# Attention and pooling decoder layer on eight cores: block 0's second value halves in step 3, another order of work on VectorE, and four weight loads for the fold

**Profile.** One profiled execution on the slowest core, in us unless ns is written; L12 is line 12 of the kernel. 1 busy time (PEld: TensorE's weight loads), 2 busy tenths in 40 slices (PEclk: granted clock), 3 DMA queues, 4 the chain that ended last, 5 costly groups with the idle time before them and its releaser, 6 DMA issues.

```text
span 1262.6 us, 29348 instructions; the slowest of 8 cores (1260.8 to 1262.6 us)
## 1 busy us (share of the span) xinstructions
PE 1226.6 (97%) x10528; PEld 648.4 (51%) x10528; DVE 797.3 (63%) x1349; ACT 746.5 (59%) x1250; POOL 387.4 (31%) x355
## 2 busy tenths in 40 slices
PE   5999999999999999999999999999999999999996
PEld 4454545546544454644644455464554445455463
DVE  3658576393496848458268685827528786664845
ACT  1555666648555564765754655576665556666483
POOL 5233150420516043050161605015024341603202
PEclk9999999999999999999999999999999999999998
DMA  9965233070060606125033330603304242340401
GB/s 202 194 138 132 46 84 93 2 175 4 19 158 18 158 2 142 36 40 137 2 79 98 68 109 19 158 3 84 93 3 117 60 113 64 77 100 2 124 12 68
DMA packets 28076, 102.00 MB, mean 81 GB/s; under 512 B 3232, under 2 KB 3488, under 8 KB 27168
## 3 DMA queue, kind: packets, MB, share of 16 engines
q1 hardware_dynamic: 21744, 77.08, 20.5%
q0 software_dynamic: 5904, 22.74, 12.5%
q10 hardware_dynamic: 288, 0.30, 0.1%
HBM read 89.30 MB, written 33.55 MB: 97 GB/s over the span
## 4 chain that ended last, share of the span: by engine, by line
PE 85%; ACT 8%; DVE 3%; issue 2%; DMA 1%; ACTq 0%; DVEq 0%; SPq 0%
PE ps L444 20%; PE pb L444 17%; PE ps L540 9%; PE ps L523 9%; PE pb L523 9%; ACT pT L810 7%; PE pb L590 5%; PE pb L481 4%; PE ps L481 2%; PE pb L654 2%; DMA Vaug<-w_ut 1%; PE pb L448 1%; PE pb L475 1%; PE ps L475 1%; PE pb L471 1%
## 5 line engine op out<-in xcount | busy, mean ns | idle before, releaser
L810 ACT ACTIVATE pT<-ps 128x1024 bf16<-128x1024 f32 x272 | 275.0, 1024 | 41.9 <-PE ps L540 25.1
L444 PE MATMUL ps<-xT,w_in_bf 128*128 128x512 bf16 x1264 | 287.9, 379 | 0.0
L444 PE MATMUL pb<-xT,w_in_bf 128*128 128x512 bf16 x1040 | 244.3, 381 | 0.9 <-DVE w_in_bf L897 0.9
L444 PEld LDWEIGHTS ps<-xT,w_in_bf 128*128 128x128 bf16 x1264 | 121.8, 98 | 138.8 <-issue 1.0
L381 POOL TENSOR_SCALAR_AFFINE_SELECT pT<-pT 128x256 bf16<-128x256 bf16 x32 | 14.6, 456 | 541.5 <-ACT pT L810 541.5
L540 PE MATMUL ps<-qn,Kn 64*128 64x512 bf16 (+3 forms) x1280 | 165.8, 345 | 4.8 <-ACT pT L810 4.8
L444 PEld LDWEIGHTS pb<-xT,w_in_bf 128*128 128x128 bf16 x1040 | 100.2, 98 | 120.5 <-issue 6.0
L590 PEld LDWEIGHTS pb<-Vaug,pT 64*128 64x128 bf16 x3584 | 124.6, 94 | 40.4 <-issue 4.9
L1075 DVE RECIPROCAL rs<-pb 128x4 f32<-128x4 f32 x64 | 11.5, 179 | 208.4 <-PE pb L590 105.1
L590 PE MATMUL pb<-Vaug,pT 64*128 64x129 bf16 x3584 | 142.2, 217 | 0.0
L523 PE MATMUL pb<-w_out_bf,yT 128*128 128x512 bf16 x512 | 120.4, 379 | 0.0
(11 more groups left out here) (131 smaller groups left out, 1788.4 us busy)
## 6 DMA issues: line engine op xcount, KB each, us to landing
xres<-x SPq DMA_DIRECT2D x64, 512.0 KB, 8.5
out<-xres SPq DMA_DIRECT2D x63, 512.0 KB, 4.3
xT<-x_tr POOLq DMA_DIRECT2D x32, 512.0 KB, 10.9
scrX<-positions SPq DMA_DIRECT2D x15, 256.0 KB, 9.2
w_in_bf<-w_in POOLq DMA_DIRECT2D x5, 512.0 KB, 29.0
Vaug<-w_ut SPq DMA_DIRECT2D x2, 1024.0 KB, 13.2
w_out_bf<-w_out POOLq DMA_DIRECT2D x1, 2048.0 KB, 66.4
xres<-w_uq SPq DMA_DIRECT2D x1, 1536.0 KB, 14.9
```

The source lines that it names most:

```text
L444: m = pe.matmul(banks[bank], lhsT=w_in_bf[:, ORDER[i], kc, :], rhs=xT[:, n % 2, kc, :], start=(kc == 0), stop=(kc == 7))
L810: act.activation(out=pT[:, t % RINGED, :], in_=scores[(t + 1) % 2][:], func=AF.Exp, scale=SCALE).then_inc(a_exp, 1)
```

**Old kernel.**

| | before |
|---|---|
| median of the timed runs | 1263.38 us |
| the profiled execution's own time | 1263.62 us |
| span of its slowest core (core 3) | 1262.6 us |
| spans of all cores | 1260.8 to 1262.6 us |
| TensorE matmul busy | 1226.6 us (97%) |
| VectorE busy | 797.3 us (63%) |
| ScalarE busy | 746.5 us (59%) |
| GpSimd busy | 387.4 us (31%) |
| chain that ended last | TensorE 85%, ScalarE 8%, VectorE 3%, issue 2%, DMA 1% |

**Computes.**

```python
h = x @ w_in
x_q, x_kv, k_rope_raw, gate_a, u_pool, gate_b = jnp.split(h, splits, axis=-1)
# mixer A: low-rank q and kv, rope, causal softmax attention, 4 heads
q = (rms_norm(x_q, q_norm_g) @ w_uq)        # heads of 128 + 64 (rope)
kv = (rms_norm(x_kv, kv_norm_g) @ w_ukv)    # keys 128, values 128 per head
s = (qn . k_nope + qr . k_rope) * scale
o = softmax(where(mask, s, neg)) @ v
y_a = o * silu(gate_a)
# mixer B: trailing means over 2/4/8/16 tokens minus the token, per-group linear
pooled = means - u_pool
y_b = (pooled @ pool_w) * pool_scale * silu(gate_b)
mix = concat([y_a, y_b]) @ w_out
x = layer_norm(2 ** 0.25 * x + mix, ln_g, ln_b)
```

**Patch.** There are three parts. The fold's weights come in four loads of 512 KB instead of two of 1 MB, each with its own semaphore, and the fold waits for one at every second piece. In groups with tg above 0, the second value halves of block 0 are done in step 3, behind a new p_pv wait, and no longer in step 4; the count of p_pv (`grouped`) goes up by one from step 3. On VectorE, groups with tg = 0 make window 0 (the one of width 2) after the first pair's `on` and no longer before it, and their four pool gates after the second pair's `on`.

```diff
 def grouped(n, t):
-    return t - 2 + (1 if n % NTG and t >= x + 2 else 0) + (1 if t >= x + 6 else 0)
+    return t - 2 + (1 if n % NTG and t >= 3 else 0) + (1 if n % NTG and t >= x + 2 else 0) + (1 if t >= x + 6 else 0)
...
-        stg_ut = Vaug_flat[:, 0:8192].bitcast(F32).rearrange("p (h g d) -> p h g d", h=2, g=4)
+        stg_ut = Vaug_flat[:, 0:8192].bitcast(F32).rearrange("p (h g d) -> p h g d", h=4, g=4)
...
-            sp.dma_start(out=stg_pw, in_=pool_w).then_inc(d_fold, 16)
-            sp.dma_start(out=stg_ut[:, 0], in_=w_ut[:, 0]).then_inc(d_fold, 16)
-            sp.dma_start(out=stg_ut[:, 1], in_=w_ut[:, 1]).then_inc(d_fold2, 16)
+            sp.dma_start(out=stg_pw, in_=pool_w).then_inc(d_fold[0], 16)
+            for part in range(4):
+                sp.dma_start(out=stg_ut[:, part], in_=w_ut[:, part]).then_inc(d_fold[part], 16)
...
-                pe.wait_ge(d_fold, 32)
                 for kc in range(8):
-                    if kc == 4:
-                        pe.wait_ge(d_fold2, 16)
+                    if kc % 2 == 0:
+                        pe.wait_ge(d_fold[kc // 2], 16 if kc else 32)
...
                 if t == 3:
                     value_halves(n, 0, 0, way, False)
                     m = value_halves(n, 1, 0, way, False)
+                    if n % NTG:
+                        m.then_inc(p_pv, 1)
+                        pe.wait_ge(p_pv, PV0[n] + 1)
+                        m = value_halves(n, 0, 0, not way, True)
...
                     pair = 0 if t < x + 2 else 1
-                    if t == 4:
-                        value_halves(n, 0, 0, way, True)
                     m = value_halves(n, t - 3, pair, way, True)
...
                 if n > 0:
                     n_win = window(n, 2, 1, n_win)
-                    n_win = window(n, 0, 2, n_win)
+                    if tg:
+                        n_win = window(n, 0, 2, n_win)
...
-                    if pair == 0:
-                        if n > 0:
-                            n_win = window(n, 1, 3, n_win)
+                    if pair == 0 and n > 0:
+                        if tg == 0:
+                            n_win = window(n, 0, 2, n_win)
+                        n_win = window(n, 1, 3, n_win)
+                    if pair == (0 if tg else 1):
                         pool_gate(n, 3, 1)
                         pool_gate(n, 2, 2)
                         pool_gate(n, 0, 3)
```

More of the change, by code:

```diff
@@ L145, in build_nc @@
     w_kr = din("w_kr", [128, 8, 64])
-    w_ut = din("w_ut", [128, 2, 4, 512])
+    w_ut = din("w_ut", [128, 4, 4, 256])
     w_uq = din("w_uq", [128, 4, 768])
@@ L238, in build_nc @@
         d_wout = sem("d_wout")
-        d_fold, d_fold2, d_wuq, d_wukv = sem("d_fold"), sem("d_fold2"), sem("d_wuq"), sem("d_wukv")
+        d_fold, d_wuq, d_wukv = [sem(f"d_fold{i}") for i in range(4)], sem("d_wuq"), sem("d_wukv")
         d_x = [sem("d_x0"), sem("d_x1")]
@@ L433, in fold_pool @@
                         m = pe.matmul(banks[FOLD_BANK[kc % 4]][:, g * 128:(g + 1) * 128],
-                                      lhsT=stg_ut[:, kc // 4, g, kc % 4 * 128:kc % 4 * 128 + 128],
+                                      lhsT=stg_ut[:, kc // 2, g, kc % 2 * 128:kc % 2 * 128 + 128],
                                       rhs=stg_pw[:, g, :], start=True, stop=True)
@@ L1172, in _laid_out @@
     w_kr = w["w_in"][:, 768:832].reshape(8, 128, 64).transpose(1, 0, 2)
-    w_ut = w["w_in"][:, 1344:1856].reshape(2, 512, 4, 128).transpose(3, 0, 2, 1)
+    w_ut = w["w_in"][:, 1344:1856].reshape(4, 256, 4, 128).transpose(3, 0, 2, 1)
     heads = np.arange(768).reshape(4, 192)
```

**After the run.** The edit hardly moved the run time (+0.46%).

The changed kernel took 1269.1 us (median of 5 runs, 1268.93 to 1269.93) against 1263.49 us: a ratio of 1.0046, with a 95% interval of 1.0035 to 1.0058. The loss of some 5.6 us lies outside the range that was given. Beside the lines of the diff, the change also lays w_ut out in memory by quarters, so that a partition's row in one load is 4 KB long and no longer 8 KB. The chip has stretches in which the cores of a die run slower, in some executions of any kernel; such runs are left out of the ratios and intervals here, and of the medians of the experiments.

A forecast was written before the change was run, and what follows sets the result against it. The prediction took TensorE, busy 97% of the span, as the bound. Gains of 1.8, 2.5 and 1 us were summed to about 5.3 us, so 1258.0 us; it forecast 1258.2 us, range 1254.8 to 1262.6 us.

The forecast's parts named there:

- The fold's weights: Kernel start: last weights land at about 18.6 us, quarters leave half of the 3.81 us fold; 1 us counted as gain.
- the strongest way to the other side: Start: four loads land some 4 us later, or matmuls between gaps run slowly; about 1265 us, no chance of its own.
- Slow matmuls between gaps: Fold at the start: matmuls between gaps run at the first group's slow pace, 5.41 us for 32; towards about 1265 us.
- VectorE's order: Groups 4, 8, 12: window 0 moved from ahead of the first reciprocal; up to 0.98 us a group, about 2.5 us.
- the pool gates: VectorE, groups 4, 8 and 12: made later, they have slack before the output projection; no gain counted.
- The crossing in step 3: Groups' step 3: eight moved matmuls fill TensorE's idle gap, less 0.1 to 0.2 us wait; about 1.8 us over 12 groups.

**Why the prediction was wrong, and where it was right.**

The prediction was 1258.2 us, faster by some 5 us; the kernel became slower by 5.6 us. The main cause is the four loads: with these alone the kernel took 1271.3 us against 1262.9, and the changed kernel with two loads again took 1259.4 us. (The three terms of the prediction, 1.8, 2.5 and 1.0 us, give 1258.1 us; it wrote 1258.0 for the sum and forecast 1258.2.)

**The fold's weights (predicted: 1.0 us gained; measured: 8.4 us lost).** The prediction let the last quarter land at the time at which the second half had landed, about 18.6 us, and counted half of the 3.81 us of fold behind it as gained. That is the step that failed. On the core that was read for the prediction the last quarter landed at 26.06 us, 7.4 us later, and on the slowest core at 26.66. The four loads have rows of 4 KB in place of 8 KB, and the queue that brings these weights takes turns piece by piece with GpSimd's queue, which brings x and the projection weights: from 12 to 18.4 us both moved 197 packets. So its share fell. With two loads as before, but read in 4 KB pieces, the kernel took 1270.0 us, so neither the number of loads nor their size is needed for a loss. With the other queue held back, the same pieces were all there by 14 us, so they are not slow by themselves. Not all of the lateness is explained by the pieces: the two loads in 4 KB pieces brought their second half at 21.9 to 22.7 us, the four loads their fourth quarter at 24.8 to 26.7 us, and what makes this difference stays open. The prediction had named smaller packets that lose share and land some 4 us later, but as the strongest way to the other side, at about 1265 us, and took only 0.9 us off its gain for it. That price was too small, and so were the 4 us.

**The matmuls after the gaps.** Slow matmuls between gaps were named too, without a term of their own. After 5.00 us without weights the slowest core's granted clock was 0.61 from 24 to 32 us and 0.75 from 32 to 40 us, partly the lower of the two levels. Its last 16 fold matmuls took 3.75 us where others took 2.02, and its first 32 projection matmuls 9.31 us in place of 7.07. Its projections start 8.48 us late, of which 1.7 are the slow last quarter, and at the start of group 0's steps it is 9.71 us late. So by a rough estimate from these numbers 3 of the 9.7 us are slow matmuls and the rest late weights. With two loads in 4 KB pieces the slowest core shows the same: 3.8 us of late weights, and 3.0 us of a slow fold.

**VectorE's order (predicted: 2.5 us; measured: 3.1 to 3.7 us).** The mechanism was right: only groups 4, 8 and 12 change, and there TensorE waited for the division behind window 0. The delay against the kernel before shrinks by 1.10, 1.45 and 1.11 us in these three groups, more than the 0.98 us a group that was given as the most. With the window alone moved, the kernel took 1259.9 us against 1263.0, and the three groups gave 0.83, 1.18 and 0.83 us. The other 0.8 us come from the pool gates, which no longer stand ahead of the second pair's division. The prediction looked only at whether they can come later without harm, which they can, and put their going away at nothing.

**The crossing in step 3 (predicted: 1.8 us in 12 groups; measured: none).** The prediction took the wait in step 3 for 0.1 to 0.2 us, for a pipeline that runs empty. It costs about 0.32 us, since value matmuls to the next scores took 1.00 us with the wait in their middle, and 0.68 us for as many without it. Together with the 0.22 us of matmuls that moved, this is more than the 0.36 us that the gap held, so the next scores came 0.19 us later and step 4 only paid it back. With this part alone the kernel took 1263.1 us against 1262.9, while TensorE's waits on ScalarE fell from 4.8 to 2.7 us. The term was mis-sized, and it was counted from the idle time of one engine, without asking what ScalarE does when its scores come later.

The sum by measured terms is 8.4 lost, 3.5 gained, thus 4.9 us slower; measured were 5.6 us in other runs. The terms come from different runs, and the 0.7 us between them stays unexplained.

**What to carry to other kernels.**

When a load is cut into smaller ones, look at the length of the contiguous piece before the number of loads: where two queues were busy at once here, each piece bought one turn, and halving it gave bandwidth to the other queue. An earlier first part is worth nothing when the last part sets the start, and gaps between the parts can leave TensorE slow: here some 3 us on the slowest core. The page "DMA: Bandwidth & Descriptors" of the Trainium skill advises, in "Rules for kernel authors", 1 MiB or more to a DMA for the most bandwidth; here loads of 1 MB lost nearly as much as four of half the size (7.1 against 8.4 us) once their pieces were 4 KB beside a second busy queue, so the size of a load was not enough. The smaller loads did land later still. And a wait put between two runs of matmuls is not free because an idle gap follows it: add its cost, here 0.32 us, to the work that is to fill the gap. Work of VectorE that is moved should be asked twice: what its new place delays, and what its old place had held up.

**What the runs showed of the hardware.**

- Two DMA queues in competition moved 197 and 197 packets in 6.4 us, with pieces of 4 KB in both. The turns were equal and the time was not: GpSimd's queue took 65.9% of the DMA engines' time for them and the other 37.2%. With nobody beside it, that other queue moved 2.36 MB by 14 us.
- A wait of TensorE on its own last matmuls, in the middle of 24, cost about 0.32 us.
- The same 16 fp32 matmuls took 3.75 us on some cores and 2.02 us on others, in one execution. The granted clock shows 1.00 up to 24 us on core 5, although its first two quarters took 3.75 us each, and with the four loads alone it shows 1.00 from 8 to 40 us on core 3, where all four quarters took 3.75 us and the projections 9.29. So in such short stretches the duration of the matmuls tells more than that column.
